# Copies and a square of the attention mixers moved from VectorE to ScalarE

**Trace summary.** The page is one execution under the profiler, slowest core; times in us unless marked ns, Lnnn a source line. Parts: engine busy times, 40 slices in busy tenths (PEclk is TensorE's granted clock), DMA queues, the critical chain, the costliest instruction groups (busy, mean ns, idle before and its releaser), DMA issues.

```text
span 3102.0 us, 56451 instructions
## 1 busy us (share of the span) xinstructions
PE 2999.0 (97%) x21828; PEld 2709.4 (87%) x21828; DVE 2126.4 (69%) x4542; ACT 1614.1 (52%) x3131; POOL 468.2 (15%) x363
## 2 busy tenths in 40 slices
PE   8989999999999989999999999899989999998999
PEld 8789999988887879999998888799768999976898
DVE  4559978799755556988879955655766565576655
ACT  5455544454555555554444455555535555564554
POOL 1212200000021112220000012123101222310122
PEclk9999999999999999999999999999989999998999
DMA  5345554444554434554444455365414556541354
GB/s 214 122 149 177 185 171 163 160 168 163 196 191 163 140 109 164 180 187 159 160 166 165 163 204 196 138 228 185 143 55 150 184 180 219 185 151 65 131 185 156
DMA packets 138651, 509.54 MB, mean 164 GB/s; under 512 B 15617, under 2 KB 16146, under 8 KB 137106
## 3 DMA queue, kind: packets, MB, share of 16 engines
q1 hardware_dynamic: 134352, 489.22, 45.8%
q10 hardware_dynamic: 4034, 16.72, 1.5%
HBM read 504.83 MB, written 1.05 MB: 163 GB/s over the span
## 4 chain that ended last, share of the span: by engine, by line
PE 88%; DVE 7%; ACT 3%; issue 1%; DMA 0%; POOL 0%; ACTq 0%; DVEq 0%; SPq 0%
PE ps L468 87%; PE ps L472 1%; ACT WH L1145 1%; DVE WL L1746 1%; ACT BIG L1280 1%; DVE BIG L1978 1%; DVE XTl L1818 0%; DVE BIG L1787 0%; DVE BIG L1973 0%; DVE BIG L2499 0%; DVE BIG L1835 0%; DMA BIG<-in_memT 0%; DVE BIG L2435 0%; DVE H L1912 0%; DVE BIG L1843 0%
## 5 line engine op out<-in xcount | busy, mean ns | idle before, releaser
L1145 ACT ACTIVATE WH<-RAW 128x512 fp32r<-128x512 f32 x1866 | 1158.2, 630 | 1078.5 <-PE ps L468 1065.6
L1746 DVE TENSOR_TENSOR WL<-RAW,WH 128x512 fp32r<-128x512 f32 x1537 | 1102.1, 724 | 718.1 <-ACT WH L1145 707.4
L468 PE MATMUL ps<-XTh,WH 128*128 128x256 f32 x3928 | 1126.3, 287 | 20.3 <-DVE XTl L1795 8.7
L468 PE MATMUL ps<-XTl,WH 128*128 128x256 f32 x3928 | 1116.3, 284 | 0.0
L468 PE MATMUL ps<-XTh,WL 128*128 128x256 f32 x3928 | 1115.8, 284 | 0.0
L2561 POOL TENSOR_TENSOR WL<-RAW,WH 128x512 fp32r<-128x512 f32 x329 | 439.3, 1335 | 2606.2 <-ACT WH L1145 2606.2
L468 PEld LDWEIGHTS ps<-XTh,WH 128*128 128x128 f32 x3928 | 757.5, 193 | 29.0 <-issue 9.9
L468 PEld LDWEIGHTS ps<-XTl,WH 128*128 128x128 f32 x3928 | 758.1, 193 | 3.0
L468 PEld LDWEIGHTS ps<-XTh,WL 128*128 128x128 f32 x3928 | 757.6, 193 | 0.0
L468 PE MATMUL ps<-WH,GH 128*128 128x512 f32 x1056 | 419.9, 398 | 6.9 <-DVE BIG L1995 2.4
L468 PE MATMUL ps<-WL,GH 128*128 128x512 f32 x1056 | 413.0, 391 | 0.0
(11 more groups left out here) (197 smaller groups left out, 2594.4 us busy)
## 6 DMA issues: line engine op xcount, KB each, us to landing
RAW<-in_w SPq DMA_DIRECT2D x933, 512.0 KB, 3.3
BIG<-in_ln ACTq DMA_DIRECT2D x4, 1024.0 KB, 7.0
BIG<-in_sk ACTq DMA_DIRECT2D x2, 1024.0 KB, 4.9
BIG<-in_na_bias ACTq DMA_DIRECT2D x2, 1024.0 KB, 5.1
BIG<-in_qk_gain ACTq DMA_DIRECT2D x2, 960.0 KB, 5.8
BIG<-in_memT ACTq DMA_DIRECT2D x4, 256.0 KB, 7.7
BIG<-in_xT ACTq DMA_DIRECT2D x1, 1024.0 KB, 5.3
H<-in_x ACTq DMA_DIRECT2D x1, 1024.0 KB, 8.1
```

The source lines that it names most:

```text
L468: return self.e.matmul(out, lhsT, rhs, start=start, stop=stop, skip_group_check=loose)
L1145: e.activation(wh, raw, ACT.Copy).then_inc(*c.hi.mark(j))
L1746: e.tensor_tensor(wl, raw, wh.bitcast(F32), ALU.subtract).then_inc(*c.lo_v.mark(j))
```

**Starting point.**

- time, median of 3: 3105.7 us (3104.99 to 3108.06)
- the profiled execution: 3103.97 us, its span 3102.0 us
- busy TensorE: 2999.0 us, 97% of the span
- busy VectorE: 2126.4 us, 69%
- busy ScalarE: 1614.1 us, 52%
- busy GpSimd: 468.2 us, 15%
- chain that ended last: TensorE 88%, VectorE 7%, ScalarE 3%

**Computes.**

```python
q, k = rope(rms_norm(q, q_gain)), rope(rms_norm(k, k_gain))   # each group its own
p = softmax(q @ k.T * scale (+ bias))
o = p @ v                                  # na, gq, dl
# df: two softmaxes of 32-wide halves
o = (p[0] - lam * p[1]) @ v
o = rms_norm(o, out_gain) * (1.0 - lambda_init)     # over the 64 columns of each head
x = x + concatenate([o_na, o_df, o_gq, o_dl]) @ w_out
```

**Modification.** ScalarE takes all turned weights in the mixers, and VectorE all in the memory attentions; ScalarE takes both banks of turned queries and keys; the square of the "df" output norm is an activation. The gain of that norm is no longer multiplied over the output rows: after the turn it is one value per partition, so it becomes the scale of the copy into XTh and the scalar of the subtraction that makes XTl. Its two columns come with the constants.

```diff
+    def probs(self, tag):
+        return self.probs_v if tag[1] == "mem" else self.probs_a
...
 # Tensor
-            self.empty[b] = (c.act if (g // 2) % 2 else c.vec).at(stage, "qk", name, g)
+            self.empty[b] = c.act.at(stage, "qk", name, g)
...
 # Scalar.pair
+        gain = {"scale": c.mix.DG[MIX.index(stage)]} if stage in MIX and g == 1 else {}
-        e.activation(hi, c.B[b][:, :].rearrange("p (a n) -> p a n", a=2), ACT.Copy).then_inc(*c.xth.mark(stage, "o", g))
+        e.activation(hi, c.B[b][:, :].rearrange("p (a n) -> p a n", a=2), ACT.Copy, **gain).then_inc(*c.xth.mark(stage, "o", g))
...
 # Scalar.attention
-                if a % 2:
+                if c.probs(tag) is c.probs_a:
...
-                    e.activation(t.PT[:, 1, :], c.B[6][:, :], ACT.Copy).then_inc(*c.probs_a.mark(tag, a))
+                    e.activation(t.PT[:, a % 2, :], c.B[6][:, :], ACT.Copy).then_inc(*c.probs_a.mark(tag, a))
...
 # Scalar.norm
-        for g in range(2, chunks, 4):
+        for g in range(0, chunks, 2):
...
-            e.activation(t.QK[:, q0 + g:q0 + g + w, :], c.B[7][:, 0:256 * w]...
+            e.activation(t.QK[:, q0 + g:q0 + g + w, :], c.B[6 + (g // 2) % 2][:, 0:256 * w]...
...
 # Scalar.od
+        self.e.wait_ge(*c.att_out.at((stage, "df"), 7))
+        self.e.activation(t.OSQ.rearrange("p (b n) -> p b n", b=2), od, ACT.Square).then_inc(*c.act.mark(stage, "od_sq"))
         yield 1.0
...
 # Vector.pair
+        if stage in MIX and g == 1:
+            e.scalar_tensor_tensor(out=lo, in0=ps, scalar=c.mix.DG[MIX.index(stage)], in1=hi.bitcast(F32),
+                                   op0=ALU.mult, op1=ALU.subtract).then_inc(*c.xtl.mark(stage, "o", g))
...
 # Vector.attention
-                if a % 2 == 0:
+                if c.probs(tag) is c.probs_v:
...
-                    e.tensor_copy(t.PT[:, 0, :], c.B[6][:, :]).then_inc(*c.probs_v.mark(tag, a))
+                    e.tensor_copy(t.PT[:, a % 2, :], c.B[6][:, :]).then_inc(*c.probs_v.mark(tag, a))
...
 # Vector.norm
-        for g in range(0, chunks, 4):
-            w = min(2, chunks - g)
-            e.wait_ge(*c.mm.at(stage, "qk", name, g))
-            e.tensor_copy(t.QK[:, q0 + g:q0 + g + w, :], c.B[6][:, 0:256 * w]...
...
 # Vector.od
-        e.wait_ge(*c.att_out.at((stage, "df"), 7))
-        self.own()
-        e.tensor_tensor(sq, od, od, ALU.mult).then_inc(*c.vec.mark())
-        self.own()
+        e.wait_ge(*c.act.at(stage, "od_sq"))
...
-        for blk in range(2):
-            e.tensor_tensor(od[:, blk], od[:, blk], t.DG.rearrange("p d -> p d").unsqueeze(1).to_broadcast([P, 4, 64]),
-                            ALU.mult).then_inc(*c.vec.mark(stage, "od", blk))
-        yield 0.5
```

More of the change, by code:

```diff
@@ L173, in __init__ @@
         self.OHB = [g8(x[:, 3, :]) for x in (self.ROWS0, self.ROWS1)]
-        self.CST = sb("CST", [P, 256 + 8 + 48 + 64], F32)
+        self.CST = sb("CST", [P, 256 + 8 + 48 + 64 + 2], F32)
         self.IDENT = self.CST[:, 0:128]
@@ L320, in views @@
         t.NAM, t.LOGC, t.RT = t.MC[:, 0:256], pairs(t.MC[:, 256:768], 2), pairs(t.MC[:, 768:944], 2)
-        t.DG, t.LV = ar(64), ar(128)
+        t.LV = ar(128)
+        t.DG = [self.CST[:, 376 + k:377 + k] for k in range(DEPTH)]
         t.lm, t.lt = ar(8), ar(64)
@@ L327, in views @@
         t.TMP = ar(768)
+        t.OSQ = ar(512)
         t.nsc = ar(640)
@@ L387, in od_steps @@
 def od_steps():
-    for cost in (1.0, 1.0, 0.5):
+    for cost in (1.0, 1.0):
         yield cost
@@ L650, in attention @@
                 m.then_inc(*c.flipped.mark(tag, a))
-                self.empty[6] = (c.probs_a if a % 2 else c.probs_v).at(tag, a)
+                self.empty[6] = c.probs(tag).at(tag, a)
                 yield ATT_STEPS["turn"]
@@ L655, in attention @@
                 h = heads[a]
-                e.wait_ge(*(c.probs_a if a % 2 else c.probs_v).at(tag, a))
+                e.wait_ge(*c.probs(tag).at(tag, a))
                 ps = self.bank(7)
@@ L1049, in attend @@
         for g in range(0, chunks, 2):
-            self.e.wait_ge(*(c.act if (g // 2) % 2 else c.vec).at(stage, "qk", name, g))
+            self.e.wait_ge(*c.act.at(stage, "qk", name, g))
         self.e.wait_ge(*c.act.at(stage, "v", "na" if name == "df" else name, 1))
@@ L1104, in done @@
         def done(g):
-            return c.vec.at(stage, "od", 1) if NAMES[g] == "df" else c.att_out.at((stage, NAMES[g]), 3)
+            return c.vec.at(stage, "od") if NAMES[g] == "df" else c.att_out.at((stage, NAMES[g]), 3)
         self.project_out(stage, "w2o", layer, lambda g: self.pair(stage, t.O, g, 6 + g % 2, [done(g)]),
@@ L1263, in pair @@
         c, e = self.c, self.e
+        gain = {"scale": c.mix.DG[MIX.index(stage)]} if stage in MIX and g == 1 else {}
+        if gain:
+            e.wait_ge(*c.pool.at("dg", MIX.index(stage)))
         if old is not None:
@@ L1581, in mix_tables @@
                  48: ("mc", t.MC, c.small["mix_c"]),
-                 60: ("dg", t.DG, c.small["d_gain"][layer].unsqueeze(0).to_broadcast([P, 64])),
                  64: ("lv", t.LV, c.small["lam"][layer].unsqueeze(0).to_broadcast([P, 128]))}
@@ L1639, in norm @@
         chunks = n * hd // 128
-        for g in range(2, chunks, 4):
+        for g in range(0, chunks, 2):
             w = min(2, chunks - g)
             e.wait_ge(*c.mm.at(stage, "qk", name, g))
-            e.activation(t.QK[:, q0 + g:q0 + g + w, :], c.B[7][:, 0:256 * w].rearrange("p (a n) -> p a n", a=w),
+            e.activation(t.QK[:, q0 + g:q0 + g + w, :], c.B[6 + (g // 2) % 2][:, 0:256 * w].rearrange("p (a n) -> p a n", a=w),
                          ACT.Copy).then_inc(*c.act.mark(stage, "qk", name, g))
@@ L1653, in od @@
         c, t = self.c, self.c.mix
+        od = t.O[:, :, 256:512]
+        self.e.wait_ge(*c.att_out.at((stage, "df"), 7))
+        self.e.activation(t.OSQ.rearrange("p (b n) -> p b n", b=2), od, ACT.Square).then_inc(*c.act.mark(stage, "od_sq"))
         yield 1.0
@@ L1958, in pair @@
         e.wait_ge(*c.xth.at(stage, "o", g))
-        e.tensor_tensor(lo, c.B[b][:, :].rearrange("p (a n) -> p a n", a=2), hi.bitcast(F32),
-                        ALU.subtract).then_inc(*c.xtl.mark(stage, "o", g))
+        ps = c.B[b][:, :].rearrange("p (a n) -> p a n", a=2)
+        if stage in MIX and g == 1:
+            e.scalar_tensor_tensor(out=lo, in0=ps, scalar=c.mix.DG[MIX.index(stage)], in1=hi.bitcast(F32),
+                                   op0=ALU.mult, op1=ALU.subtract).then_inc(*c.xtl.mark(stage, "o", g))
+        else:
+            e.tensor_tensor(lo, ps, hi.bitcast(F32), ALU.subtract).then_inc(*c.xtl.mark(stage, "o", g))
     def attention(self, tag, t, heads, O, nlam=None, d1=None):
@@ L2452, in norm @@
             yield
-        chunks = n * hd // 128
-        for g in range(0, chunks, 4):
-            w = min(2, chunks - g)
-            e.wait_ge(*c.mm.at(stage, "qk", name, g))
-            e.tensor_copy(t.QK[:, q0 + g:q0 + g + w, :], c.B[6][:, 0:256 * w].rearrange("p (a n) -> p a n", a=w)).then_inc(
-                *c.vec.mark(stage, "qk", name, g))
         self.pace.reached.add((stage, "made", name))
@@ L2472, in od @@
         od = t.O[:, :, 256:512].rearrange("p b (h d) -> p b h d", d=64)
-        sq = t.TMP[:, 0:512].rearrange("p (b h d) -> p b h d", b=2, h=4)
-        e.wait_ge(*c.att_out.at((stage, "df"), 7))
-        self.own()
-        e.tensor_tensor(sq, od, od, ALU.mult).then_inc(*c.vec.mark())
-        self.own()
+        sq = t.OSQ.rearrange("p (b h d) -> p b h d", b=2, h=4)
+        e.wait_ge(*c.act.at(stage, "od_sq"))
         e.tensor_reduce(t.nsc[:, 0:8].rearrange("p (b h) -> p b h", b=2), sq, AX, ALU.add).then_inc(*c.vec.mark(stage, "od_ss"))
@@ L2483, in od @@
         e.tensor_tensor(od, od, t.nsc[:, 8:16].rearrange("p (b h) -> p b h", b=2).unsqueeze(3).to_broadcast([P, 2, 4, 64]),
-                        ALU.mult).then_inc(*c.vec.mark())
+                        ALU.mult).then_inc(*c.vec.mark(stage, "od"))
         yield 1.0
-        self.own()
-        e.wait_ge(*c.pool.at("dg", layer))
-        for blk in range(2):
-            e.tensor_tensor(od[:, blk], od[:, blk], t.DG.rearrange("p d -> p d").unsqueeze(1).to_broadcast([P, 4, 64]),
-                            ALU.mult).then_inc(*c.vec.mark(stage, "od", blk))
-        yield 0.5
     def normed(self, stage, name, b):
@@ L2708, in mix_tables @@
             yield
-        e.wait_ge(*c.load(f"dg{layer}"))
-        e.tensor_scalar(t.DG, t.DG, 1.0 - init, None, ALU.mult).then_inc(*c.pool.mark("dg", layer))
+        e.wait_ge(*c.load("cst"))
+        e.tensor_scalar(t.DG[layer], t.DG[layer], 1.0 - init, None, ALU.mult).then_inc(*c.pool.mark("dg", layer))
         yield
@@ L2917, in _small @@
     columns = [w.reshape(-1, 8, 128).transpose(2, 0, 1).reshape(128, -1) for w in (norms, lns)]
+    columns.append(np.tile(x["diff_out_norm_2"], (1, 2)).T)
     s["cst"] = np.concatenate([cst] + columns, axis=1)
@@ L2931, in _small @@
     s["qk_gain"] = np.stack(gains)
```

(1 more changed line is left out.)

**Predicted.** The prediction took TensorE to bound the kernel, its few stops in the mixers alone moving the end. Its terms, 3.4 + 1.0 - 1.6 - 1.0 - 1.0, came to about 1 us slower: 3106.5 us, range 3098 to 3114.

**Outcome.** The changed kernel takes 3096.33 us in the median of 8 runs (3095.1 to 3097.4), beside 3105.34 us before (8 runs, 3103.54 to 3108.06).

The account below looks back on a forecast made before the run.

Parts of the forecast that it names:

- within 0.2%: Whole kernel: the time after the change stays within 0.2% of the time before; chance 0.49.
- TensorE bounds the kernel, and only its stops count: Whole kernel, mixers too: TensorE is the bound, and only the few places where it stands still can move the end.
- The copy of an even head will end about 1 us later: Mixers: on ScalarE an even head's copy of turned weights follows two exponentials, not the row maximum, ending about 1 us later.
- 3.4 us lost in both mixers: Turned weights: even heads come to wait as odd ones do, 5.1 against 3.4 us, losing 1.7 us per mixer.
- waits by releaser: One mixer: TensorE waits about as often for either engine's copy, 5.1 us for ScalarE's and 3.4 us for VectorE's.
- 0.8 us won per mixer: Long stop of 4.75 us behind the output norm: the gain's 0.75 us leave its chain; the clock falls behind it as before.
- 0.5 us per mixer: Mixers: with VectorE freer, the maxima behind its rope operations come somewhat earlier, winning 0.5 us per mixer.
- Queries and keys, 1.0 us lost: Mixers: both banks of queries and keys copied on one engine cost perhaps another 0.5 us per mixer.
- The memory attentions, 1 us won: Memory attentions: VectorE's copy doesn't stand behind exponentials, winning perhaps 1 us.
- The way to the other side: Freer VectorE shortens stops of 4.75 and 2.8 us, TensorE's clock stays up, about 3097 us; faster by over 0.2%: 0.26.

**Why the prediction was wrong.**

The prediction said 3106.5 us with a range of 3098 to 3114 and gave "within 0.2%" the best chance. The kernel became 0.29% faster, 3096.33 us.

**The main cause.** The gain has two parts of about the same size, and both act on the same late stops of TensorE in the mixers. The first is the place of the work. The pacer lays the steps of the attentions between the weight halves (blocks of six 128x512 matmuls); for the output norm it had three steps, of 1.0, 1.0 and 0.5 units, and has two, of 1.0 each. By that the order of TensorE's matmuls changes at two places in each mixer, and at one of them a weight half comes to lie between two turns (transposes of softmax weights) where TensorE had stood still for 2.00 us. Taking only the half step away in the kernel before, with all work left on its engines, gave a ratio of 0.9981 (0.9972 to 0.999), 5.9 us. The whole change with only the half step put back took 3100.5 us, ratio 0.9985 (0.9976 to 0.9994), where the whole change has 0.9971 (0.9962 to 0.998): 4.3 us of the 9 are the half step's, and no run of one reaches the range of the other. The second part is the moved work, above all the turned weights: with them alone on ScalarE the kernel took 3101.51 us beside 3104.45, ratio 0.9988 (0.9979 to 0.9997), 3.7 us by the ratio. The parts don't add up, as they act on the same stops: the norm's part with the half step gone reached 3094.92 us, ratio 0.9971, without any moved copy.

**What a filled stop is worth.** In the profiled runs, more than its own length. With the half step alone gone, the two stretches from the long stop of 4.75 us to the end of the mixers took 104.4 us for 112.1, and of the 7.7 us only 3.5 are idle time; 4.2 us are the same matmuls at a higher granted clock (0.89 and 0.91 for 0.86). With the whole change the two stretches took 106.5 us, 2.9 of the 5.5 us won there being idle time. Every profiled kernel that keeps both VectorE's copies and the half step has 0.85 or 0.86 in them (six stretches); without the half step, or with the copies moved, it is 0.86 to 0.91 (ten stretches).

**TensorE bounds the kernel, and only its stops count: right in the main.** TensorE's idle time in the two mixers fell from 36.5 to 28.0 us, which is 8.5 of the 9.9 us by which the mixers became shorter. Where a part of the change was made alone, the clock behind the stops gave as much again, as said above.

**"The copy of an even head will end about 1 us later": right; "3.4 us lost in both mixers": wrong, and this is the step of the sum that failed.** With the turned weights alone moved, the copy of head 0 of the dilated attention came late as forecast (TensorE's stop before the next turn was 2.18 us, 1.19 before). The sum left out what VectorE's copy had held up: it stood between the maximum of one head and the bias of the next, so the next maximum, its exponentials and ScalarE's own copy behind them came late. Without it that next stop was 0.43 us for 2.00, so that the two together were 2.6 us for 3.2. The prediction had added up waits by releaser, 5.1 us for ScalarE's copies and 3.4 us for VectorE's, as if the first were ScalarE's own price; part of it was VectorE's queue, one link further back. Its window also ended at 2330 us, ahead of the end of the very stop of 2.00 us (2330.65 us); over the whole mixer ScalarE's copies were waited for 7.3 us. Measured, this part won 3.7 us where 3.4 us of loss were forecast.

**The pacer's half step: left out of the sum.** It stood in the diff, in one line, and the prediction has no term for it. It takes no work away, so no count of work shows it; the order of TensorE's matmuls does. Taken away alone it won 5.9 us.

**"0.8 us won per mixer" at the long stop, with the clock falling behind it as before: right for the stop, not seen in the time.** The stop, in which scores wait for a maximum behind the output norm, went from 4.75 us to 3.98 with the whole change, and the granted clock is 0.50 for 8 us behind it before and after. But with the norm's work changed and the half step kept, where the stop was 3.72 and 3.71 us, the kernel took 3103.53 us beside 3104.23 (ratio 0.9997, 0.9988 to 1.0006): the time doesn't tell it from zero. The 0.5 us per mixer that the prediction gave to earlier maxima elsewhere was not measured by itself.

**Queries and keys, 1.0 us lost: not borne out.** With both banks of them alone on ScalarE the ratio was 0.9996 (0.9987 to 1.0005), and the long stop became shorter (3.33 and 3.68 us). **The memory attentions, 1 us won: not seen.** No run moved them alone; TensorE's idle time up to 880 us is 23.0 us before and after, and from 880 to 1200 us 20.2 and 20.4 us.

**The way to the other side** was named as a clock that stays up behind shorter stops, at 3097 us. The time was close, the mechanism was not what happened: behind the long stop the clock fell in every kernel, to 0.50 to 0.54 over the next 8 us. With the whole change the granted clock in the mixers is 0.93 and 0.94, for 0.93 and 0.93 before, and the busy time there fell by 1.4 us alone. A higher clock did carry most of the norm's part with the half step gone (0.96 in both mixers, the same matmuls 293.3 us busy for 301.5 with the half step), but not by a freer VectorE shortening the stops of 4.75 and 2.8 us: these were 3.71 and 2.82 us there in the first mixer, and 3.72 and 2.81 us with the half step kept, at 0.93.

What stays open: the moved copies on top of the norm's part with the half step gone brought nothing more (0.9971 both), although TensorE's idle time is 28.0 us with them and 31.9 without. What they win in stops seems to be lost in granted clock (0.93 and 0.94 for 0.96); why the clock falls where it does wasn't tested. Open too is where all of the half step's 4 us in the changed kernel come from: of the 5.8 us between the mixers of the two profiled runs, 3.0 lie ahead of the long stop, where the order of the matmuls is the same.

**What to carry to other kernels.**

Where several engines run one interleaved order, read a diff for its pacing constants as closely as for its work: moving a block of matmuls by one place can fill a stop of 2 us, though no engine has less to do. When one engine's copy seems slow, go back one link: ask which instruction of another engine, queued between two heads, kept its input late; waits by releaser name only the last link, and a window that ends inside a stage can miss the stop that matters. Parts of a change that fill the same stop don't add up, so try each with the others' pacing held fixed.

**What the runs showed of the hardware.**

The clock is worth about as much as the stops here (4.2 and 3.5 us of the 7.7 us that the half step alone won behind the long stops). Behind a stop of 2.01 us, in which the second head's turn waited for ScalarE's copy, the 128x512 matmuls took 0.63 us each at a granted clock of 0.50; in the same place of the program, but with the weight half ahead of that turn, they took 0.39 us at 1.00. These are two levels, 1.2 and 2.4 GHz, as "TensorE: Matmul & The Clock Gate" (the Trainium skill, Part 1, What's actually happening) names them; this case's trace agrees, as its matmuls of this shape start 0.43 us apart at 0.50 and 0.23 us apart at 1.00.

Runs of one program spread together with the clock: the eight runs of the norm's part with the half step gone took 3092.3 to 3095.7 us at a mean granted clock of 0.986 to 0.989 (five runs), and 3098.5 to 3099.4 us at 0.983 to 0.984 (three runs). It is not so in every kernel: with the turned weights alone moved, one run took 3099.71 us at 0.983 and another 3101.88 us at 0.987. Outside the mixers the eight profiled runs took 2764.6 us to 2769.9 us, the extremes in the kernel before and in that with only the half step taken away, which have the same work and the same order of matmuls there. A single profiled run, such as the one that put its mixers 11.0 us apart from those of its twin with the half step, is therefore read for its stops, and not for its length: the stop ahead of head 1's turn is 2.00 or 2.01 us in all six mixers of the kernels that keep VectorE's copy and the half step.
